# Down products of the experts in plain FP32 on 32-column tiles of the array, with 96 slots an expert

### Which function is being tuned?

```python
def moe_swiglu(h, w_router, b_router, w1, w3, w2):
    logits = (h @ w_router) + b_router
    top_v, top_i = lax.top_k(logits, 2)
    top_w = jax.nn.softmax(top_v, axis=-1)
    combine = jnp.sum(jax.nn.one_hot(top_i, 8) * top_w[..., None], axis=-2)
    out = jnp.zeros_like(h)
    for e in range(8):
        out = out + combine[..., e:e + 1] * ((silu(h @ w1[e]) * (h @ w3[e])) @ w2[e])
    return out
```

### Which lines change?

The down units are no longer split: TensorE takes them from the staging buffer in plain FP32, with unsplit hidden rows (ehT) as the stationary side. An expert has 96 slots, as three blocks of 32; a product of one block is a 32-column tile of the array. For each unit there are 12 such products with 512 moving columns, in three groups of four on the four tiles; one group writes a bank that holds halves of the contraction side by side, in separate rows. Scatter then takes 64-partition halves of y_rows with two turned selections (sel_ab, selT), whose products sum the halves up. The low part elo is written over the staging buffer, ehi has four buffers, a staging buffer is free again when TensorE has used the unit, and the sums of squares of the last norm all follow the last scatter. With 96 slots there may be up to three passes.

```diff
-SPLIT = 3
+SPLIT = 4
+TOK = 32
...
-SLOTS = 128
+SLOTS = 96
+PASSES = -(-SEQ // SLOTS)
...
+def up_unit(i):
+
+    return 3 * (i // 2) - 1 + i % 2 if i >= 2 else i
+
+
+def down_unit(pc):
+
+    return 3 * pc + 4 if pc + 1 < EXPERTS * CHUNKS else MOE_UNITS - 1
...
-    elo = ex.take("elo", [P, SPLIT, 4 * 512], F32R)
+
+    elo = Region(phase).take("elo", [P, STAGE, 4 * 512], F32R)
 
     et = ex.take("et", [P, 2, CW])
     eu = ex.take("eu", [P, 2, CW])
-    ehT_hi = ex.take("ehT_hi", [P, 2, 2, SLOTS], F32R)
-    ehT_lo = ex.take("ehT_lo", [P, 2, 2, SLOTS], F32R)
+    ehT = ex.take("ehT", [P, 2, 2, SLOTS])
...
+    sel_ab = htok.take("sel_ab", [P, 2, 2, P])
+    iota_ab = htok.take("iota_ab", [P, 2, P])
+    selT = htok.take("selT", [P, 2, 2, SEQ], F32R)
...
-                sp.wait_ge(S("e_lo_done"), passed("e_lo_done", p) + v0 + (w + 1))
+                sp.wait_ge(S("e_used"), passed("e_used", p) + v0 + (w + 1))
...
-            def hi(v0, w):
+            def hi(v0, i):
+
+                w = up_unit(i)
                 act.wait_ge(S(f"e_in{w % STAGE}"), passed("e_in", p) + v0 * 16 + 16 * (w // STAGE + 1))
-                act.wait_ge(used, passed("e_used", p) + v0 * STAGE + (w + 1))
-                act.activation(ehi[:, w % SPLIT, :], estage[:, w % STAGE, :], ACT.Copy).then_inc(S("e_hi_done"), 1)
+                if i >= SPLIT:
+                    act.wait_ge(used, passed("e_used", p) + v0 * STAGE + (STAGE + up_unit(i - SPLIT) + 1))
+                elif p >= 1:
+                    act.wait_ge(used, passed("e_used", p) + STAGE)
+                else:
+                    act.wait_ge(S("ht_full"), 8)
+                act.activation(ehi[:, i % SPLIT, :], estage[:, w % STAGE, :], ACT.Copy).then_inc(S("e_hi_done"), 1)
...
-            def hidden_hi(c_, pc):
+                act.activation(w_slot[:, x % 2, :], ps[2][:, 2 * SLOTS:2 * SLOTS + 2], ACT.Copy).then_inc(S("w_slot"), 1)
+                act.activation(selT[:, x % 2, :, :], ps[7][:, :].rearrange("p (a t) -> p a t", a=2), ACT.Copy).then_inc(S("selT"), 1)
+
+            def hidden(c_, pc):
 
                 act.wait_ge(S("tr_full"), passed("tr_full", p) + c_ + (pc + 1))
-                act.activation(ehT_hi[:, pc % 2, :, :], ps[2][:, pc % 2 * 256:pc % 2 * 256 + 256].rearrange("p (b s) -> p b s", s=SLOTS), ACT.Copy)\
-                    .then_inc(S("ehT_hi"), 1)
+                act.activation(ehT[:, pc % 2, :, :], ps[2][:, 0:2 * SLOTS].rearrange("p (b s) -> p b s", s=SLOTS), ACT.Copy)\
+                    .then_inc(S("ehT"), 1)
...
-            def lo(v0, w):
-                dve.wait_ge(S("e_hi_done"), passed("e_hi_done", p) + v0 * STAGE + (w + 1))
-                dve.tensor_tensor(elo[:, w % SPLIT, :], estage[:, w % STAGE, :], ehi[:, w % SPLIT, :], ALU.subtract)\
+            def lo(c_, i):
+
+                w = up_unit(i)
+                dve.wait_ge(S("e_hi_done"), passed("e_hi_done", p) + 2 * c_ + (i + 1))
+                dve.tensor_tensor(elo[:, w % STAGE, :], estage[:, w % STAGE, :], ehi[:, i % SPLIT, :], ALU.subtract)\
...
+                for t in range(2):
+                    dve.tensor_scalar(sel_ab[:, t, :, :], iota_ab[:, :, :], one_of(posm[:, p, t, :], e, x), None, ALU.is_equal).then_inc(S("sel_ab"), 1)
...
-            def hidden_lo(c_, pc):
-                dve.wait_ge(S("ehT_hi"), passed("ehT_hi", p) + c_ + (pc + 1))
-                dve.tensor_tensor(ehT_lo[:, pc % 2, :, :], ps[2][:, pc % 2 * 256:pc % 2 * 256 + 256].rearrange("p (b s) -> p b s", s=SLOTS),
-                                  ehT_hi[:, pc % 2, :, :], ALU.subtract).then_inc(S("ehT_lo"), 1)
...
+        def spread(q, slot, banks):
+
+            for i in range(2):
+                kk = 2 * q + i
+                for part in range(2):
+                    for ab in range(2):
+                        for f in range(2):
+                            rows = slice(2 * TOK * f, 2 * TOK * (f + 1))
+                            ins = pe.matmul(ps[banks[f]][:, i * SEQ:(i + 1) * SEQ], y_rows[rows, 4 * part + 2 * ab + kk // 2, kk % 2 * P:kk % 2 * P + P],
+                                            selT[rows, slot, ab, :], start=(part == 0 and ab == 0), stop=(part == 1 and ab == 1))
+            return ins
...
-                for t in range(2):
-                    pe.transpose(ps[7][:, t * P:(t + 1) * P], sel[:, t, :].bitcast(F32), ident[:, :])
-                for t in range(2):
-                    ins = pe.matmul(ps[7][:, SEQ:SEQ + 1], sel[:, t, :].bitcast(F32), one_of(comb[:, t, :], e, x), start=(t == 0), stop=(t == 1))
+                pe.wait_ge(S("sel_ab"), passed("sel_ab", p) + e * 2 + 2 * (x + 1))
+                for ab in range(2):
+                    for t in range(2):
+                        pe.matmul(ps[2][:, 2 * SLOTS + ab:2 * SLOTS + ab + 1], sel_ab[:, t, ab, :], one_of(comb[:, t, :], e, x), start=(t == 0), stop=(t == 1))
+                for ab in range(2):
+                    for t in range(2):
+                        ins = pe.transpose(ps[7][:, ab * SEQ + t * P:ab * SEQ + (t + 1) * P], sel_ab[:, t, ab, :], ident[:, :])
...
-                    ins = pe.transpose(ps[2][:, pc % 2 * 256 + i * P:pc % 2 * 256 + (i + 1) * P], eu[:, pc % 2, i * P:(i + 1) * P], ident[:, :])
+                    ins = pe.transpose(ps[2][:, i * SLOTS:(i + 1) * SLOTS], eu[0:SLOTS, pc % 2, i * P:(i + 1) * P], ident[0:SLOTS, 0:SLOTS])
...
-            def down(c_, pc, c, v0, w):
-
-                hi, lo = split_unit(v0, w)
-                pe.wait_ge(S("ehT_hi"), passed("ehT_hi", p) + c_ + (pc + 1))
-                for i in range(2):
-                    a_hi, a_lo = ehT_hi[:, pc % 2, i, :], ehT_lo[:, pc % 2, i, :]
-                    first, last = c == 0 and i == 0, c == CHUNKS - 1 and i == 1
+            def down(c_, v0, pc):
+
+                w, c = down_unit(pc), pc % CHUNKS
+                first, last = c == 0, c == CHUNKS - 1
+                pe.wait_ge(S(f"e_in{w % STAGE}"), passed("e_in", p) + v0 * 16 + 16 * (w // STAGE + 1))
+                pe.wait_ge(S("ehT"), passed("ehT", p) + c_ + (pc + 1))
+                rows = estage[:, w % STAGE, :]
+                for b in range(2):
                     for f in range(2):
-                        cols = slice(i * D + f * 512, i * D + f * 512 + 512)
-                        pe.matmul(ps[3 + f][:, :], a_hi, hi[:, cols], start=first, stop=False)
-                        pe.matmul(ps[3 + f][:, :], a_hi, lo[:, cols], start=False, stop=False)
-                    if i == 0:
-                        pe.wait_ge(S("ehT_lo"), passed("ehT_lo", p) + c_ + (pc + 1))
-                    for f in range(2):
-                        cols = slice(i * D + f * 512, i * D + f * 512 + 512)
-                        ins = pe.matmul(ps[3 + f][:, :], a_lo, hi[:, cols], start=False, stop=last)
+                        for i in range(2):
+                            at = (2 * f + i) * TOK
+                            pe.matmul(ps[3][at:at + TOK, :], ehT[:, pc % 2, b, i * TOK:(i + 1) * TOK], rows[:, b * D + f * 512:b * D + f * 512 + 512],
+                                      start=(first and b == 0), stop=(last and b == 1))
+                for f in range(2):
+                    for b in range(2):
+                        at = (2 * f + b) * TOK
+                        ins = pe.matmul(ps[4][at:at + TOK, :], ehT[:, pc % 2, b, 2 * TOK:3 * TOK], rows[:, b * D + f * 512:b * D + f * 512 + 512],
+                                        start=first, stop=last)
                 ins.then_inc(used, 1)
 
-            def scatter(e, x, fills):
-
-                if 0 in fills:
+            def scatter(e, x, q):
+
+                if q == 0:
                     pe.wait_ge(S("y_lo_e"), passed("y_lo_e", p) + e * 2 + 2 * x)
                     pe.wait_ge(S("selT"), passed("selT", p) + e + x)
-                for k4 in fills:
-                    if k4 < 2:
-
-                        pe.wait_ge(S("xg_lo"), passed("xg_lo", p) + e * 2 + (2 * x + k4 + 1))
-                    else:
-                        pe.wait_ge(S("x_add"), passed("x_add", p) + e * KD + (KD * (x - 1) + 2 * (k4 - 1)))
-                    for i in range(2):
-                        kk = 2 * k4 + i
-                        o = ps[5 + k4 % 2][:, i * SEQ:(i + 1) * SEQ]
-                        at = kk % 2 * P
-                        pe.matmul(o, y_rows[:, kk // 2, at:at + P], selT[:, (x - 1) % 2, :], start=True, stop=False)
-                        ins = pe.matmul(o, y_rows[:, 4 + kk // 2, at:at + P], selT[:, (x - 1) % 2, :], start=False, stop=True)
-                    ins.then_inc(S("sc_full"), 1)
+                    pe.wait_ge(S("xg_lo"), passed("xg_lo", p) + e * 2 + (2 * x + 2))
+                else:
+                    pe.wait_ge(S("x_add"), passed("x_add", p) + e * KD + (KD * (x - 1) + 4))
+                spread(q, (x - 1) % 2, (5, 6)).then_inc(S("sc_full"), 1)
...
-                if tag == "fn" and k4 >= 2:
-                    last_squares(2 * (k4 - 2))
```

(149 more changed lines are left out.)

97 lines of the change are left out of this document (44 added, 53 removed).

### What does the profiler show before the change?

How to read it: one execution, slowest core, us unless ns; L and a number is a source line. 1 busy time by engine, 2 the same in 40 slices (tenths; PEclk the granted TensorE clock), 3 DMA queues, 4 the chain that set the end, 5 groups by cost and what they waited for, 6 DMA issues and landing times.

```text
span 1955.9 us, 24019 instructions
## 1 busy us (share of the span) xinstructions
PE 1923.2 (98%) x9350; PEld 1540.7 (79%) x9350; DVE 1354.4 (69%) x1594; ACT 989.9 (51%) x1085; POOL 86.1 (4%) x127
## 2 busy tenths in 40 slices
PE   7999999999999999999999999999999999999997
PEld 6785666667788888878788988888888888888886
DVE  4663344478667646456355568989898989898996
ACT  4423333322522122234443376777777777777775
POOL 0050000010000001001100000000000000000000
PEclk9999999999999999999999999999999999999998
DMA  9412112255356557513243289999999999999990
GB/s 380 133 73 86 67 52 97 87 194 183 108 170 196 179 176 241 182 65 140 87 150 130 98 366 351 359 348 359 348 358 350 358 349 357 350 357 351 356 354 24
DMA packets 72835, 438.75 MB, mean 224 GB/s; under 512 B 9232, under 2 KB 10000, under 8 KB 28560
## 3 DMA queue, kind: packets, MB, share of 16 engines
q1 hardware_dynamic: 61056, 394.18, 53.4%
q0 software_dynamic: 11664, 43.00, 6.7%
HBM read 436.09 MB, written 1.05 MB: 223 GB/s over the span
## 4 chain that ended last, share of the span: by engine, by line
PE 93%; DVE 3%; ACT 2%; issue 1%; DMA 1%; SPq 0%; ACTq 0%; DVEq 0%
PE ps L1706 12%; PE ps L1708 12%; PE ps L1707 12%; PE ps L2146 8%; PE ps L2148 8%; PE ps L2147 8%; PE ps L1959 6%; PE ps L2160 4%; PE ps L2161 4%; PE ps L2166 4%; PE ps L1908 2%; PE ps L1867 2%; PE ps L1934 1%; PE ps L1837 1%; PE ps L1919 1%; PE ps L2130 1%
## 5 line engine op out<-in xcount | busy, mean ns | idle before, releaser
L1508 DVE TENSOR_TENSOR elo<-estage,ehi 128x2048 fp32r<-128x2048 f32 x264 | 604.6, 2291 | 74.8 <-ACT ehi L970 74.1
L970 ACT ACTIVATE ehi<-estage 128x2048 fp32r<-128x2048 f32 x264 | 505.8, 1917 | 119.3 <-PE ps L2148 71.0
L1706 PE MATMUL ps<-h_hi,whi 128*128 128x512 f32 (+1 forms) x960 | 368.6, 384 | 8.1 <-DVE h_lo L1132 4.6
L1708 PE MATMUL ps<-h_hi,wlo 128*128 128x512 f32 (+1 forms) x960 | 344.3, 359 | 0.0
L1707 PE MATMUL ps<-h_lo,whi 128*128 128x512 f32 (+1 forms) x960 | 344.1, 358 | 0.0
L2146 PE MATMUL ps<-ehi,xg_hi 128*128 128x512 f32 x704 | 282.8, 402 | 1.0 <-DVE elo L1508 1.0
L2148 PE MATMUL ps<-ehi,xg_lo 128*128 128x512 f32 x704 | 275.3, 391 | 0.0
L2147 PE MATMUL ps<-elo,xg_hi 128*128 128x512 f32 x704 | 275.0, 391 | 0.0
L1092 DVE TENSOR_TENSOR wlo<-stage,whi 128x2048 fp32r<-128x2048 f32 x79 | 180.7, 2288 | 98.2 <-ACT whi L704 98.0
L704 ACT ACTIVATE whi<-stage 128x2048 fp32r<-128x2048 f32 x79 | 150.8, 1909 | 164.0 <-PE ps L1708 163.9
L1706 PEld LDWEIGHTS ps<-h_hi,whi 128*128 128x128 f32 x960 | 181.1, 189 | 51.3 <-issue 12.8
(11 more groups left out here) (238 smaller groups left out, 2341.7 us busy)
## 6 DMA issues: line engine op xcount, KB each, us to landing
estage<-in_moe SPq DMA_DIRECT2D x264, 1024.0 KB, 5.2
stage<-in_split SPq DMA_DIRECT2D x79, 1024.0 KB, 5.4
gw<-in_mods POOLq DMA_DIRECT2D x80, 512.0 KB, 3.8
dw<-in_direct SPq DMA_DIRECT2D x36, 512.0 KB, 3.8
mw_a<-in_early SPq DMA_DIRECT2D x8, 512.0 KB, 8.2
mw_b<-in_early SPq DMA_DIRECT2D x8, 512.0 KB, 14.9
xT<-in_x SPq DMA_DIRECT2D x4, 512.0 KB, 5.4
gw<-in_cond_rows SPq DMA_DIRECT2D x1, 1024.0 KB, 17.7
```

What stands on the lines that cost most here:

```text
L970: act.activation(ehi[:, w % SPLIT, :], estage[:, w % STAGE, :], ACT.Copy).then_inc(S("e_hi_done"), 1)
L1508: dve.tensor_tensor(elo[:, w % SPLIT, :], estage[:, w % STAGE, :], ehi[:, w % SPLIT, :], ALU.subtract)\
L1706: pe.matmul(out, hi, rhs_hi, start=first, stop=False)
L1708: ins = pe.matmul(out, lo, rhs_hi, start=False, stop=last)
```

### How fast was the old version?

| what | value |
|---|---|
| time, median of 3 runs | 1958.88 us |
| span of the profiled execution | 1955.9 us |
| PE busy | 1923.2 us (98%) |
| PEld, DVE, ACT busy | 79%, 69%, 51% |
| PE share of the chain that ended last | 93% |
| HBM read | 436.09 MB |
| loads of expert units | 264 of 1024.0 KB |
| DVE, making of elo | 264 of 2291 ns |
| ACT, making of ehi | 264 of 1917 ns |
| granted PE clock in the slices of the experts | 9 (90% or more), 8 in the last slice |

### What was predicted before the run?

TensorE was taken to bound the expert stage. The terms -8 - 4 + 6 + 7 + 4 gave +5 us, or -2 us if the scatter's halves overlap; the point between gave 1960 us, range 1942 to 1984 us.

### What happened to the run time?

Slower: a run takes 1.5% more time than it did.

The changed kernel takes 1990.07 us (median of 4 runs, 1985.29 to 1990.13) against 1958.64 us before: 1.0149 times the time, with a 95% interval of 1.0132 to 1.0166. The forecast was 1960 us, with a range of 1942 to 1984 us. All experts stay within 96 tokens, so neither a second nor a third pass runs: there are still 264 loads of 1 MB.

A forecast was written before the change was run, and what follows sets the result against it.

The forecast's parts named there:

- The way between the whole array and the tiles: Down units: changes between whole array and tiles, twice a unit, estimated at 0.05 to 0.1 us a unit, +6 us in the sum.
- The products on the tiles themselves: Down units: three rounds of tile products take 2.64 us instead of 2.73 us, 0.09 us less a unit, -8 us over 88.
- the overlap of tiles: Tiles of 32 columns run together: two rounds of four products kept TensorE busy 1.92 us; eight in turn would be 7 us.
- the forecast's own sum: Whole kernel: -8 - 4 + 6 + 7 + 4 = +5 us, or -2 us if the scatter's halves overlap.
- the slower side: Expert stage: tiles start late after every full-array instruction or overlap less; at 0.3 us a unit +26 us, 1985 us.
- The turned selections: Experts: two more turned selections and more small products add some 4 us.
- The 96 slots: Experts: turning 96 rows instead of 128 gives back some 4 us more, by estimate.
- the end hardly moves: End of the kernel: hardly any change in time, with no term in the sum.
- TensorE bounds the stage: Expert stage: between 1500 and 1600 us TensorE is busy all of the time at full clock; VectorE has about 90 us of work.
- what VectorE and ScalarE save: Expert stage: the 88 of 264 splits taken from VectorE and ScalarE are off the path.
- The halves of the scatter: Scatter, 32 instructions on half the rows: same 1.9 us if two halves overlap, else +15 us for 8 experts; half counted, +7.

### Why was the forecast wrong?

**The way between the whole array and the tiles.** The forecast put it at 0.05 to 0.1 us a down unit, +6 us in all. Measured: 0.3 us, +26 us over 88 units, and this is the main cause of the slower kernel. The products on the tiles themselves are as cheap as forecast or better: 2.57 us a unit, not 2.64, against 2.73 before, which is worth 14 us. (The forecast took 0.88 us for a product from the distance to a following product on 128*64 tiles. The eight records in between start 0.43 us apart, so a product costs 0.86 us, and the last 0.09 us were already a way into tiles.) So the unit went from 2.73 to 2.88 us instead of down. The run that doubled the ways and kept all products took 2018.6 us, against 1990.1 us, and 0.31 us for each extra way; the run with plain FP32 on the whole array showed no loss when the precision changes (0.23 us in front, 3.66 = 8 x 0.429 + 0.23 us behind).

This step failed on a row that was there to be read. The forecast took the overlap of tiles from the busy time of a group before which TensorE had waited for a load, and did not read the distances to its neighbours. At 35 us in the trace of the kernel before, the same kind of products stands between FP32R products on the whole array:

```profile
35.08 0.39 PE L1708 MATMUL ps<-h_hi,wlo 128*128 128x512 f32 x1
35.40 1.92 PE L1729 MATMUL ps<-mw_b,cond 128*32 128x512 f32 x16
37.25 0.50 PE L1706 MATMUL ps<-h_hi,whi 128*128 128x512 f32 x1
37.59 0.40 PE L1707 MATMUL ps<-h_lo,whi 128*128 128x512 f32 x1
```

It is 0.32 us to the first tile product instead of 0.23, and 37.59 - 35.40 = 2.19 us where two rounds and one FP32R product need 4 x 0.43 + 0.23 = 1.95 us. Together 0.33 us; 88 times that is 29 us. With it in place of the 6 us the forecast's own sum, +5 us, becomes +28 us, or about 1987 us.

The Trainium skill, on its page TensorEngine Tiling (Array Packing), section Key Properties, says: "Changing tiling mode (not just tile) drains the TensorE". The trace agrees: the loss stands at the changes between 128*128 or 128*96 and 128*32, and nowhere between FP32R and plain FP32. The page gives no time for it; here it is about 0.3 us there and back.

**What the forecast called the slower side.** It named this very mechanism, tiles that start late after every whole-array instruction, as the strongest way to the slower side, at 0.3 us a unit and 1985 us. Size and mechanism were right, and it was held to be the less likely case. The measured 1990 us lie above even this. The shorter rounds gave more than forecast, but three other terms cost more.

- *The turned selections.* Forecast with other small products at +4 us, measured +6.0 us: each expert now turns two selections and makes two columns of slot weights, 10.7 us in place of 4.7 us for the eight of them.
- *The 96 slots.* Forecast as a gain of 4 us in turning. That gain is there (2 us in turning, 2 us in the first product behind it), but FP32R products with 96 stationary columns start 0.231 us apart in place of 0.227 us. The kernel before with 96 slots alone took 1963.3 us against 1958.4 us. The slower starts were not in the sum.
- *Start and end.* The forecast said that the end hardly moves and had no term for the start. The profile of the changed kernel lost 11 us there. With the code of the third pass left out, which never runs, it took 1981.7 us against 1988.2 us in the same rounds, so 6.6 us hang on that code. How is open: at the start the clock between 16 and 28 us was 0.57 or 0.86 with the code and 1.00 without it, while the second stop of 1.4 to 1.5 us before the last scatter is missing in one of the kernels that have the code. Of the other 4 us or so, 2 to 3 lie behind the last gate/up product: also without the code it was 28.9 and 28.0 us from there to the end in two profiles, against 26.0 us before the change. Why is not settled.

**What was right.** TensorE bounds the stage, and what VectorE and ScalarE save (88 of 264 splits) is off the path: VectorE's share went from 69% to 57%, and its idle time before the low parts from 75 to 301 us, without use. The halves of the scatter do overlap: its 32 products take 16.0 us for seven experts against 13.3 us for 16 products each. The scatter is a change of shape too, with FP32R on both sides: the first gate/up product behind it is 0.31 us ahead of the next one, in the kernel before 0.23 us.

**The sum as measured**, in the stream of the experts: +26 us for the ways, -14 us for the shorter rounds, +6 us for selections, +3 us for the scatter and -2 us for turning make +19 us; 20.8 us were measured. The 2 us that remain stand in the row of gate/up, where the kernel with 96 slots alone was 3.6 us longer. With 6.6 us for the unused code and some 4 us at the start and the end, this makes the 31.4 us between the medians.

### What carries over to other kernels?

Price a change of the array's shape by itself, before the products: look in the trace for a place where tile products stand between whole-array ones, and take the distances from the last start before to the second start behind, not the busy time of an isolated group. Tiles pay when many rounds follow each other without a change; here three rounds save 0.16 us and the way costs 0.3 us. And work taken from engines that are not the bottleneck is worth only what it lets the bottleneck do less of.

### What did the runs show of the hardware?

- A plain FP32 product with 512 moving columns costs 0.86 us in a stream, in two records 0.43 us apart, alone on the whole array or four at once on 32-column tiles; changing between FP32R and plain FP32 costs nothing on the whole array (0.23 us in front, and eight records 0.429 us apart with the first FP32R product behind them took 8 x 0.429 + 0.23 = 3.66 us).
- From the whole array to 32-column tiles and back costs TensorE about 0.3 us (0.31 us for each extra way, 0.33 us at 35 us in the kernel before): 0.09 us on the way in and about 0.2 us on the way out.
- FP32R products with 96 stationary columns start 0.231 us apart, those with 128 columns 0.227 us.
- A kernel with the code of a third pass that is never entered took 6.6 us longer than the same kernel without it (1988.2 against 1981.7 us). Four profiles with that code show a granted clock of 0.57 or 0.86 between 16 and 28 us, four without it 1.00. How the code does this is open.
